# Chunked recurrent scan of one core: gram-by-value products added in PSUM within the scan, state update as one 128-row matmul

## The chip, the cores and the metric

The kernel runs on one core of one Trainium2 chip. The metric is the time of one execution on the device in microseconds (us). A core has a matrix engine (TensorE, PE in the profile; its weight loads are listed apart as PEld), a vector engine (VectorE, DVE), a scalar engine (ScalarE, ACT), GpSimd (POOL) and SyncE (SP), which here issues DMAs. The engines run their own instruction lists and meet only at semaphores.

## What is computed

The program is a whole network of two blocks; nearly all of it is untouched here. The part that matters is the recurrence of the first block's even mixer: eight heads of 64, a 64x64 state for each head, run over 512 tokens (256 of the context, then 256 of the latents) forwards and once more backwards.

```python
def _rwkv7_scan(S0, r, w, k, v, kk, a):
    def step(S, inp):
        r_t, w_t, k_t, v_t, kk_t, a_t = inp
        sa = jnp.einsum('bhvk,bhk->bhv', S, kk_t)
        S = (S * w_t[:, :, None, :] - sa[..., None] * (kk_t * a_t)[:, :, None, :]
             + v_t[..., None] * k_t[:, :, None, :])
        return S, jnp.einsum('bhvk,bhk->bhv', S, r_t)
...
    yf_c, Sf_c = _rwkv7_scan(S0, r_c, wf_c, k_c, v_c, kk_c, a_c)
    yb_c, Sb_c = _rwkv7_scan(S0, *_flip_seq(r_c, wb_c, k_c, v_c, kk_c, a_c))
    yf_l, _ = _rwkv7_scan(Sf_c, r_l, wf_l, k_l, v_l, kk_l, a_l)
    yb_l, _ = _rwkv7_scan(Sb_c, *_flip_seq(r_l, wb_l, k_l, v_l, kk_l, a_l))
```

## The kernel before

`rwkv_chunks_stage(net, d)` is one stage of the program, run for the forward direction (d=0) and then for the backward direction (d=1); all engines meet where a stage begins and where it ends. The 512 tokens are cut into 8 chunks of 64 tokens, taken in 4 pairs. The eight heads stand as (t, o): t counts four column groups, o the lower or upper 64 partitions. A matmul of one head and one chunk is 64 rows by 64 columns, so that two heads, or four quadrants of the array, can be at work at a time. In float32 each matmul leaves two records in the trace. With b and k the scaled update and key vectors, kk and r the readers, and v the values, a chunk's solved values u come from u = inverse x (state x kk + gram(k, kk) x v); the chunk's output is state x r + gram(k, r) x v - gram(b, r) x u, and the new state is the decayed old state + k x v - b x u.

The stage has these parts, in each engine's order of instructions:

- **Products per pair** (`products`, L3172 to L3189). PE makes the grams of a pair, the first level of the triangular inverse, and eight transposes that turn b into bank 6 and k into bank 7 (L3189). DVE masks the grams into the buffer RING (L3344, L3349), POOL begins the inverse (L3304) and masks a level (L3298), and ACT copies the turned tokens out of the banks in `copy_tokens` (L2848), four copies of 64x256 for b and then four for k. PE waits for these copies before it turns the next pair.
- **Level 0.** For each pair PE multiplies the masked gram(k, kk) by the values (16 matmuls, `across`, L3199) and ACT copies the result in three copies (L3322, twice L3324) over that gram in RING.
- **Levels 1 to 5 of the inverse**, one Fori loop of PE. In each of the five passes PE makes `across` products for the four pairs (L3199), ACT copies them out (L3322, L3324), PE multiplies again (L3231, L3232), DVE subtracts into the inverse (L3358, and L3362 for decays in the first passes) and POOL masks the next level (L3298).
- **The scan over chunks j = 0..7**, the only part in which each step needs the one before. PE: state x kk (L3249), state x r into the output bank (L3257), k x v in two halves (L3240), inverse x right-hand side (L3264), v x gram into a value bank (L3270), b x (-u) (L3283), and gram x (-u) into the output bank (L3287). DVE adds the level-0 product to the right-hand side (L3367), decays the state (L3374), adds k x v (L3379; L3377 a copy for j = 0) and adds b x (-u) (L3381), on which PE's next chunk waits (`state_ready`). Then it adds the output: L3387 for d=0, where ACT has copied the value bank (L3332), L3389 and L3391 for d=1. ACT copies -u (L3328).

For j = 0 the state is zero: PE's L3264 reads the level-0 product in RING, without DVE. DVE reaches its part of the scan only after its last L3358 of level 5, since it runs its list in order.

## Time and profile before

| what | us |
|---|---|
| median of 3 runs | 2006.39 |
| the three runs | 2005.78, 2006.39, 2009.97 |
| the profiled execution, its own time | 2003.86 |
| span of that execution in the trace | 2002.0 |

The trace covers the span; 1.86 us of the profiled execution lie around it. A trace row gives the start in the span, the length, the engine, the line, the operation, the tiles (out<-in), the shape and the number of records that are put together. What stands in square brackets is how long the engine sat idle before the row and what ended that idle time; "issue" is idle time in which it waited for nothing that the profile shows. The two stages stand at 315 to 409 us (d=0) and 433 to 525 us (d=1) of the span: the products at their start, the level loop in the middle (to 382 in d=0), the scan at the end.

### The profile page before, as it was taken

How to read it: one execution, taken by the hardware profiler on the slowest of the kernel's cores; microseconds unless marked ns; L12 is line 12 of the kernel's file. 1: busy time of each engine (PE TensorE's matmuls, PEld its weight loads, DVE VectorE, ACT ScalarE, POOL GpSimd, SP SyncE). 2: the span in 40 equal slices, each digit the busy share in tenths (PEclk: the TensorE clock that was granted, in tenths of full speed). 3: DMA queues.
4: the chain of work that ended last, by engine and by line, in shares of the span. 5: the costliest groups of instructions: out<-in, count | busy, mean ns of one | idle time of the engine just before them, and what ended most of it. 6: DMA issues, size and time to landing. Idle time of an engine off the chain costs nothing. (4 is left out here: it accounts for less than half of the span.)

```text
span 2002.0 us, 42924 instructions
## 1 busy us (share of the span) xinstructions
PE 1849.9 (92%) x18352; PEld 1619.1 (81%) x18352; DVE 1252.0 (63%) x2170; ACT 858.9 (43%) x1588; POOL 289.3 (14%) x341
## 2 busy tenths in 40 slices
PE   7999887878899999999999699999789999889997
PEld 5787546857588888888878699999589999679997
DVE  4574786676657523543766778745668756677753
ACT  4321566446334211221537445534654345564432
POOL 0201203314040000013002111012030012021001
PEclk8999888979999999999999899999899999999998
DMA  9752750020523232322420356554135465225543
GB/s 323 208 175 84 255 188 3 2 65 2 163 76 100 85 105 84 105 85 85 147 64 1 100 178 188 188 185 155 43 127 190 148 190 190 85 85 190 190 153 100
DMA packets 248982, 254.68 MB, mean 127 GB/s; under 512 B 6914, under 2 KB 247186, under 8 KB 248690
## 3 DMA queue, kind: packets, MB, share of 16 engines
q1 hardware_dynamic: 239214, 242.85, 37.9%
q10 hardware_dynamic: 8740, 8.51, 1.3%
q8 instruction: 121, 1.98, 0.4%
q0 software_dynamic: 864, 0.98, 0.3%
q14 instruction: 43, 0.35, 0.1%
HBM read 251.28 MB, written 1.05 MB: 126 GB/s over the span
## 5 line engine op out<-in xcount | busy, mean ns | idle before, releaser
L529 DVE TENSOR_TENSOR RING_rounded<-RING,SC_rounded 128x1024 fp32r<-128x1024 f32 (+2 forms) x390 | 462.1, 1227 | 229.9 <-ACT SC_rounded L522 229.4
L549 PE MATMUL bank<-OT_rounded,SC_rounded 128*128 128x256 f32 (+1 forms) x1808 | 575.7, 318 | 14.5 <-DVE HT_rounded L1115 6.8
L550 PE MATMUL bank<-HT_rounded,SC_rounded 128*128 128x256 f32 (+1 forms) x1808 | 570.8, 316 | 0.0
L551 PE MATMUL bank<-OT_rounded,RING_rounded 128*128 128x256 f32 (+1 forms) x1808 | 569.2, 315 | 0.0
L522 ACT ACTIVATE SC_rounded<-RING 128x1024 fp32r<-128x1024 f32 (+2 forms) x390 | 372.6, 1006 | 331.2 <-DMA RING<-in_l_mlp_w 184.1
L549 PEld LDWEIGHTS bank<-OT_rounded,SC_rounded 128*128 128x128 f32 x1808 | 343.5, 190 | 43.8 <-DVE HT_rounded L1115 7.6
L551 PEld LDWEIGHTS bank<-OT_rounded,RING_rounded 128*128 128x128 f32 x1808 | 342.8, 190 | 25.5
L550 PEld LDWEIGHTS bank<-HT_rounded,SC_rounded 128*128 128x128 f32 x1808 | 342.9, 190 | 21.7
L549 PE MATMUL bank<-PT_rounded,SC_rounded 128*128 128x256 f32 (+1 forms) x896 | 277.6, 310 | 5.1 <-DVE RING_rounded L529 5.1
L550 PE MATMUL bank<-PT_rounded,SC_rounded 128*128 128x256 f32 (+1 forms) x896 | 276.7, 309 | 0.0
L551 PE MATMUL bank<-PT_rounded,RING_rounded 128*128 128x256 f32 (+1 forms) x896 | 276.0, 308 | 0.0
L549 PEld LDWEIGHTS bank<-PT_rounded,SC_rounded 128*128 128x128 f32 x896 | 168.5, 188 | 17.0 <-DVE RING_rounded L529 6.3
L551 PEld LDWEIGHTS bank<-PT_rounded,RING_rounded 128*128 128x128 f32 x896 | 168.3, 188 | 10.7
L550 PEld LDWEIGHTS bank<-PT_rounded,SC_rounded 128*128 128x128 f32 x896 | 168.4, 188 | 9.5
L550 PE MATMUL bank<-OT_rounded,SC_rounded 128*128 128x256 f32 (+1 forms) x336 | 101.2, 301 | 0.0
L549 PE MATMUL bank<-HT_rounded,SC_rounded 128*128 128x256 f32 (+1 forms) x272 | 84.3, 310 | 13.4 <-DVE OT_rounded L1468 5.5
L796 DVE SCALAR_TENSOR_TENSOR XT<-bank,MOD,XT 128x256 f32<-128x256 f32 x48 | 21.3, 479 | 112.6 <-PE bank L551 112.6
L551 PE MATMUL bank<-HT_rounded,RING_rounded 128*128 128x256 f32 (+1 forms) x272 | 83.1, 306 | 0.0
L3358 DVE TENSOR_TENSOR SC<-SC,bank 128x512 f32<-128x512 f32 (+1 forms) x80 | 50.9, 681 | 35.6 <-PE bank L3232 35.1
L776 ACT ACTIVATE PT<-bank 128x512 f32<-128x512 f32 x32 | 18.9, 598 | 123.6 <-PE bank L551 123.6
L838 DVE TENSOR_TENSOR PT<-PT 128x512 f32<-128x512 f32 x32 | 22.1, 690 | 74.7 <-ACT PT L776 74.7
L550 PEld LDWEIGHTS bank<-OT_rounded,SC_rounded 128*128 128x128 f32 x336 | 64.8, 193 | 2.2
(570 smaller groups left out, 2805.9 us busy)
## 6 DMA issues: line engine op xcount, KB each, us to landing
RING<-in_l_mlp_w SPq DMA_DIRECT2D x64, 1024.0 KB, 5.3
RING<-in_w_ffn_in SPq DMA_DIRECT2D x44, 1024.0 KB, 5.1
RING<-in_l_mod_w SPq DMA_DIRECT2D x32, 1024.0 KB, 5.5
RING<-in_l_w_in SPq DMA_DIRECT2D x25, 1024.0 KB, 6.3
RING<-in_w_ffn_out SPq DMA_DIRECT2D x16, 768.0 KB, 4.8
RING<-in_w_in SPq DMA_DIRECT2D x10, 1024.0 KB, 5.2
RING<-in_w_ffn_out SPq DMA_DIRECT2D x16, 640.0 KB, 4.3
PT<-in_l_mod_w SPq DMA_DIRECT2D x8, 1024.0 KB, 10.4
```

The costliest lines, as they stand in the source:

```text
L522: act.activation(net.high4(s, m)[:, 0:self.w.kts[s], :], net.ring_half(net.RING, s, m, self.w.kts[s]), ACT.Copy).then_inc(self.high_ready, 1)
L529: net.nc.vector.tensor_tensor(low, whole, net.high4(s, m)[:, 0:self.w.kts[s], :].bitcast(F32), ALU.subtract).then_inc(self.split_ready, 1)
L549: net.nc.tensor.matmul(bank[:, tokens], high, x_high, start=start, stop=False)
L550: net.nc.tensor.matmul(bank[:, tokens], high, x_low, start=False, stop=False)
L551: return net.nc.tensor.matmul(bank[:, tokens], low, x_high, start=False, stop=stop)
L776: act.activation(hidden.whole[:, 2 * q + m, :], part.bank(q, m)[:, :], ACT.Relu).then_inc(part.taken, 1)
L796: return nc.vector.scalar_tensor_tensor(into, bank[:, tokens], net.MOD[:, gate + tile, j:j + 1], into, ALU.mult, ALU.add)
L838: link(nc.vector.tensor_tensor(whole, whole, whole, ALU.mult))
L3358: nc.vector.tensor_tensor(inv, inv, bank, ALU.subtract).then_inc(doubled, 1)
```

## The change

Level 0 is gone: its 64 matmuls and ACT's 12 copies. In its place `from_values(j + 1)`, which PE runs in the scan behind inverse x right-hand side of chunk j, starts the accumulation of the next chunk in PSUM: gram x v into bank 0, where state x kk is then added, and v x gram into the next output bank, where state x r and gram x (-u) are then added. DVE only copies the finished right-hand side out of bank 0. For j = 0 as well the right-hand side is now copied by DVE.

The state's update becomes one matmul for each head with 128 rows: b and k of a head are kept above one another (`tokens[o]`, filled by `copy_turned`, which needs both banks), and -u and v above one another in a new buffer `updates` (two of them, in PT). ACT writes one half of -u and DVE the other; POOL copies the values into it one chunk ahead. The separate k x v product, its sum on DVE and the value bank are gone; for d=1 one add of the output is gone, and for d=0 ACT copies the output bank.

```diff
-        self.btok, self.ktok = self.bd, self.kd
+        self.tokens = [self.bd, self.kd]
...
+        self.updates = [net.PT[:, n, :].rearrange("p (o t m) -> p o t m", o=2, t=4) for n in (30, 31)]
...
+def copy_turned(act, tokens, bank, cp, swap):
+
+    by_head = bank[:, :].rearrange("p (t o m) -> p t o m", t=4, o=2)
+    for q in range(2):
+        for o in range(2):
+            last = act.activation(tokens[o][half(1 - o if swap else o), :, 2 * cp + q, :], by_head[half(q), :, o, :], ACT.Copy)
+    return last
...
-            for x, cp in enumerate(pairs):
-                pe.wait_ge(*read_last[x][0])
-                pe.wait_ge(*read_last[x][1])
-                across(x, cp, lambda c, q, t, o: mem.gram[half(1 - o), c, 1, t, 0, :],
-                       lambda c, q, t, o: mem.vtok[half(1 - o), t, c, :])
+            pe.wait_ge(gram_masked, 16)
+            pe.wait_ge(first_masked, 8)
+            pe.wait_ge(tok_copied, 8)
...
+            def from_values(j):
+                c = chunks[j]
+                for t, o in heads:
+                    last = nc.tensor.matmul(net.ps[0][half(1 - o), at(t)], mem.gram[half(1 - o), c, 1, t, 0, :],
+                                            mem.vtok[half(1 - o), t, c, :], start=(t == 0), stop=(j == 0),
+                                            skip_group_check=True)
+                    if t == 3 and o:
+                        last.then_inc(values_ready, 1)
+                    nc.tensor.matmul(out_bank(j)[half(o), at(t)], mem.vtok[half(1 - o), t, c, :],
+                                     mem.gram[half(1 - o), c, 1, t, 1, :], start=(t == 0), stop=False, skip_group_check=True)
...
+                else:
+                    pe.wait_ge(doubled, inverted(1))
+                    from_values(0)
+                pe.wait_ge(rhs_copied, j + 1)
...
+                    from_values(j + 1)
+                pe.wait_ge(updates_set, j + 1)
+                pe.wait_ge(u_copied[0], j + 1)
+                pe.wait_ge(u_copied[1], j + 1)
                 if j < 7:
                     for t, o in heads:
-                        last = nc.tensor.matmul(net.ps[2][half(o), at(t)], mem.btok[half(o), t, c, :],
-                                                mem.minus_u[half(o), t, :], start=True, stop=True)
+                        last = nc.tensor.matmul(net.ps[2][half(o), at(t)], mem.tokens[o][:, t, c, :], update[:, o, t, :],
+                                                start=True, stop=True)
...
             for n, cp in enumerate(pairs):
-                for b, (bank, of) in enumerate(((net.ps[6], mem.btok), (net.ps[7], mem.ktok))):
-                    act.wait_ge(tok_turned, 2 * n + b + 1)
-                    copy_tokens(act, of, bank, cp, b == 1).then_inc(tok_copied, 1)
-            for lv in range(N_LEVELS + 1):
+                act.wait_ge(tok_turned, 2 * n + 2)
+                for b in range(2):
+                    copy_turned(act, mem.tokens, net.ps[6 + b], cp, b == 1).then_inc(tok_copied, 1)
+            for lv in LV:
...
-                act.activation(mem.minus_u.rearrange("p t m -> p (t m)"), net.ps[1][:, 0:256], ACT.Copy,
-                               scale=-1.0).then_inc(u_copied, 1)
+                act.activation(mem.updates[j % 2][half(0), 0].rearrange("p t m -> p (t m)"), net.ps[1][half(0), 0:256],
+                               ACT.Copy, scale=-1.0).then_inc(u_copied[0], 1)
...
+                nc.vector.tensor_copy(mem.rhs.rearrange("p t m -> p (t m)"), net.ps[0][:, 0:256]).then_inc(rhs_copied, 1)
...
+                nc.vector.tensor_scalar(mem.updates[j % 2][half(1), 1].rearrange("p t m -> p (t m)"), net.ps[1][half(1), 0:256],
+                                        -1.0, None, ALU.mult).then_inc(u_copied[1], 1)
```

How this stands in the engines' lists, at the three places that the prediction speaks of. First ACT, from the last token copies of the stage to its first copies of the levels; `tok_turned` counts the turned banks and `y_ready` the `across` products. Before:

```order
L2848 ACTIVATE PT<-bank 64x4x64 [waits rwkv_chunks0_tok_turned]
L2848 ACTIVATE PT<-bank 64x4x64 x3
L2848 ACTIVATE HT<-bank 64x4x64 [waits rwkv_chunks0_tok_turned]
L2848 ACTIVATE HT<-bank 64x4x64 x3
L3322 ACTIVATE RING<-bank 128x4x64 [waits rwkv_chunks0_y_ready]
```

and after:

```order
L2849 ACTIVATE PT<-bank 64x4x64 [waits rwkv_chunks0_tok_turned]
L2849 ACTIVATE HT<-bank 64x4x64
L2849 ACTIVATE PT<-bank 64x4x64
L2849 ACTIVATE HT<-bank 64x4x64
L2849 ACTIVATE PT<-bank 64x4x64
L2849 ACTIVATE HT<-bank 64x4x64
L2849 ACTIVATE PT<-bank 64x4x64
L2849 ACTIVATE HT<-bank 64x4x64
L3326 ACTIVATE PT<-bank 128x256 [waits rwkv_chunks0_y_ready]
```

One wait, for both banks, stands where there was one for each bank, and the copies into RING are not there. Second, DVE from its last subtraction of level 5 into the scan, where `kv_ready` is k x v, `values_ready` gram x v and `u_ready` inverse x right-hand side. Before:

```order
L3358 TENSOR_TENSOR SC<-SC,bank 64x2x256
L3377 COPY SC<-bank 128x256 [waits rwkv_chunks0_kv_ready]
L3381 TENSOR_TENSOR SC<-SC,bank 128x256 [waits rwkv_chunks0_state_summed,rwkv_chunks0_dve_own]
L3387 TENSOR_TENSOR OT<-OT,bank 128x4x64 [waits rwkv_chunks0_values_copied,rwkv_chunks0_out_ready]
L3367 TENSOR_TENSOR SC<-RING,bank 128x256 [waits rwkv_chunks0_rhs_ready]
```

and after:

```order
L3362 TENSOR_TENSOR SC<-SC,bank 64x2x256
L3370 COPY SC<-bank 128x256 [waits rwkv_chunks0_values_ready]
L3376 TENSOR_SCALAR PT<-bank 64x256 [waits rwkv_chunks0_u_ready]
L3385 COPY SC<-bank 128x256 [waits rwkv_chunks0_state_summed]
L3370 COPY SC<-bank 128x256 [waits rwkv_chunks0_rhs_ready]
```

Behind the last subtraction stands now the copy of the first right-hand side, on which PE's inverse product of chunk 0 waits. Third, PE in one chunk of the scan. Before:

```order
L3264 MATMUL bank<-SC 64x64 [waits rwkv_chunks0_rhs_added]
L3264 MATMUL bank<-SC 64x64 x7
L3240 MATMUL bank<-SC,HT 64x64 x4
L3270 MATMUL bank<-RING,SC 64x64 x8
L3283 MATMUL bank<-SC,PT 64x64 [waits rwkv_chunks0_u_copied]
L3283 MATMUL bank<-SC,PT 64x64 x7
```

and after, where L3244 and L3249 go on alternating, eight of each, and so do the two forms of L3285, four of each:

```order
L3271 MATMUL bank<-SC 64x64 [waits rwkv_chunks0_rhs_copied]
L3271 MATMUL bank<-SC 64x64 x7
L3244 MATMUL bank<-SC,RING 64x64 [waits rwkv_chunks0_out_taken]
L3249 MATMUL bank<-RING,SC 64x64
...
L3285 MATMUL bank<-PT 64x64 [waits rwkv_chunks0_u_copied1,rwkv_chunks0_u_copied0,rwkv_chunks0_updates_set]
L3285 MATMUL bank<-PT,HT 64x64
```

Between the inverse product and the update stand now the 16 products of the next chunk, and the update waits for three semaphores where it waited for one.

## Rows read from the trace of the kernel before

**Rows 1.** The page, first part: busy us of each engine, share of the span, instructions.

```profile
PE 1849.9 (92%) x18352; PEld 1619.1 (81%) x18352; DVE 1252.0 (63%) x2170; ACT 858.9 (43%) x1588; POOL 289.3 (14%) x341
```

**Rows 2.** Windows: length, busy PE, PEld, DVE, ACT, POOL, granted clock, DMA share, GB/s.

```profile
382.00:409.00 27.00, 23.66 (x772) 21.60 (x768) 13.98 (x36) 5.76 (x15) 0.00 (x0) 1.00 0.01 4
349.00:352.40 3.40, 3.40 (x130) 3.40 (x134) 1.52 (x3) 2.23 (x6) 3.17 (x6) 0.50 0.00 0
```

**Rows 3.** The timeline of ACT from token copies to level 1, d=0.

```profile
324.20 1.55 ACT L2848 ACTIVATE PT<-bank 64x256 f32<-64x256 f32 x4 [0.74 <-PE bank L3189]
...
333.51 1.55 ACT L2848 ACTIVATE HT<-bank 64x256 f32<-64x256 f32 x4
335.08 0.39 ACT L3322 ACTIVATE RING<-bank 128x256 f32<-128x256 f32 x1
...
339.84 0.39 ACT L3322 ACTIVATE PT<-bank 128x256 f32<-128x256 f32 x1
```

**Rows 4.** The timeline of PE: turned tokens, level 0's last pair, level 1's first.

```profile
323.50 0.66 PE L3189 MATMUL bank<-CONST,PT 128*128 128x128 f32 x4
324.00 0.60 PE L3189 MATMUL bank<-CONST,HT 128*128 128x128 f32 x4
...
335.20 0.69 PE L3199 MATMUL bank<-SC,RING 64*64 64x64 f32 x32 [0.99 <-ACT HT L2848]
336.47 0.69 PE L3199 MATMUL bank<-SC 64*64 64x64 f32 x32 [0.58 <-ACT RING L3324]
```

**Rows 5.** The timeline of PE in passes 1, 2 and 5 of the level loop.

```profile
344.54 0.27 PE L3231 MATMUL bank<-PT,SC 64*64 64x64 f32 x1 [1.16 <-issue]
...
348.23 0.27 PE L3231 MATMUL bank<-SC 64*64 64x64 f32 x1 [1.60 <-issue]
...
348.94 3.65 PE L3199 MATMUL bank<-SC 64*64 64x64 f32 x128 [0.36 <-issue]
...
372.86 2.39 PE L3199 MATMUL bank<-SC 64*64 64x64 f32 x125 [0.22 <-DVE SC L3358]
...
465.47 0.21 PE L3231 MATMUL bank<-SC 64*64 64x64 f32 x1 [1.86 <-issue]
```

**Rows 6.** The timeline of DVE from level 5 into the scan, d=0.

```profile
376.32 5.70 DVE L3358 TENSOR_TENSOR SC<-SC,bank 64x512 f32<-64x512 f32 x8 [1.84 <-PE bank L3232]
381.95 0.41 DVE L3377 COPY SC<-bank 128x256 f32<-128x256 f32 x1
382.39 0.42 DVE L3381 TENSOR_TENSOR SC<-SC,bank 128x256 f32<-128x256 f32 x1
```

**Rows 7.** The timeline of PE over one chunk of the scan, d=0.

```profile
386.68 0.51 PE L3249 MATMUL bank<-SC,PT 64*64 64x64 f32 x10 [0.22 <-DVE SC L3381]
...
387.88 0.68 PE L3264 MATMUL bank<-SC 64*64 64x64 f32 x16 [0.16 <-DVE SC L3367]
...
388.63 0.63 PE L3270 MATMUL bank<-RING,SC 64*64 64x64 f32 x16
389.05 0.68 PE L3283 MATMUL bank<-SC,PT 64*64 64x64 f32 x16
...
390.41 0.30 PE L3249 MATMUL bank<-SC,PT 64*64 64x64 f32 x3 [0.22 <-DVE SC L3381]
```

**Rows 8.** The timeline of DVE and ACT over the same chunk.

```profile
387.40 0.42 DVE L3367 TENSOR_TENSOR SC<-RING,bank 128x256 f32<-128x256 f32 x1 [0.47 <-PE bank L3249]
388.61 0.39 ACT L3328 ACTIVATE SC<-bank 128x256 f32<-128x256 f32 x1 [2.64 <-PE bank L3264]
389.84 0.42 DVE L3381 TENSOR_TENSOR SC<-SC,bank 128x256 f32<-128x256 f32 x1 [0.51 <-PE bank L3283]
```

**Rows 9.** The timeline of DVE: the last row of stage d=1.

```profile
524.61 0.42 DVE L3391 TENSOR_TENSOR OT<-OT,bank 128x256 f32<-128x256 f32 x1
```

**Rows 10.** The timeline of PE and PEld elsewhere: 128-row tiles of 64 columns, and what follows.

```profile
1121.05 1.09 PE L3951 MATMUL bank<-PT 128*64 128x128 f32 x16 [0.25 <-ACT PT L4019]
1122.08 0.22 PEld L3928 LDWEIGHTS bank<-RING 64*64 64x64 f32 x8 [0.17 <-issue]
```

More of the change, by code:

```diff
@@ L3233, in _ @@
                     last.then_inc(x_ready, 1)
[L3235 to L3242 removed]
+            def from_values(j):
[8 more added lines that the diff above has]
+                                     mem.gram[half(1 - o), c, 1, t, 1, :], start=(t == 0), stop=False, skip_group_check=True)
+            for j, c in enumerate(chunks):
+                out, update = out_bank(j), mem.updates[j % 2]
                 pe.wait_ge(doubled, inverted(j // 2))
@@ L3254, in _ @@
+                pe.wait_ge(rhs_copied, j + 1)
+                for t, o in heads:
+                    last = nc.tensor.matmul(net.ps[1][half(o), at(t)], mem.inv[half(1 - o), c, o, t, :],
+                                            mem.rhs[half(1 - o), t, :], start=True, stop=True)
+                last.then_inc(u_ready, 1)
+                if j < 7:
+                    if j:
+                        pe.wait_ge(out_taken, j)
                     else:
                         pe.wait_ge(doubled, inverted(2))
-                    for t, o in heads:
-                        nc.tensor.matmul(out[half(o), at(t)], mem.state[half(o), j % 2, t, :], mem.kr[half(o), t, c, 1, :],
-                                         start=(t == 0), stop=False, skip_group_check=True)
@@ L3289, in _ @@
                 last.then_inc(out_ready, 1)
-                if j == 0:
-                    pe.wait_ge(doubled, inverted(3))
-                    from_values()
         @st.gpsimd
@@ L3309, in _ @@
                     level(lv, x, cp)
+            for j, c in enumerate(chunks):
+                pool.wait_ge(*((x_ready, level_done(N_LEVELS, j)) if j < 2 else (out_ready, j - 1)))
+                for o in range(2):
+                    step = pool.tensor_copy(mem.updates[j % 2][half(1 - o), o], mem.vtok[half(1 - o), :, c, :])
+                step.then_inc(updates_set, 1)
         @st.scalar
@@ L3320, in _ @@
                     same, swapped = (net.ps[2 * x + q][:, 0:256].rearrange("p (t m) -> p t m", t=4) for q in range(2))
-                    first, second = [mem.gram[:, 2 * cp + q, 1, :, 0, :] for q in range(2)] if lv == 0 else mem.y[x]
+                    first, second = mem.y[x]
                     act.activation(first, same, ACT.Copy)
@@ new lines, in _ @@
+                old, new = (mem.state[:, (j + b) % 2] for b in range(2))
+                if 0 < j < 7:
+                    kept = link.later(nc.vector.tensor_tensor(new, old, carried(j - 1).unsqueeze(2).to_broadcast([P, 4, HALF]),
+                                                              ALU.mult))
+                dve.wait_ge(u_ready, j + 1)
+                nc.vector.tensor_scalar(mem.updates[j % 2][half(1), 1].rearrange("p t m -> p (t m)"), net.ps[1][half(1), 0:256],
+                                        -1.0, None, ALU.mult).then_inc(u_copied[1], 1)
@@ L3370, in _ @@
                 if j < 7:
-                    old, new = (mem.state[:, (j + b) % 2] for b in range(2))
-                    values, sums = (net.ps[n][:, 0:256].rearrange("p (t m) -> p t m", t=4) for n in (5, 2))
+                    sums = net.ps[2][:, 0:256].rearrange("p (t m) -> p t m", t=4)
+                    dve.wait_ge(state_summed, j + 1)
                     if j:
-                        link(nc.vector.tensor_tensor(new, old, carried(j - 1).unsqueeze(2).to_broadcast([P, 4, HALF]), ALU.mult))
@@ L3375, in _ @@
-                    dve.wait_ge(kv_ready, j + 1)
-                    if j == 0:
-                        link(nc.vector.tensor_copy(new, values))
-                    else:
-                        link(nc.vector.tensor_tensor(new, new, values, ALU.add))
-                    dve.wait_ge(state_summed, j + 1)
-                    nc.vector.tensor_tensor(new, new, sums, ALU.add).then_inc(state_ready, 1)
-                dve.wait_ge(out_ready, j + 1)
-                out = mem.out[:, :, c, :]
-                bank, values = (v[:, 0:256].rearrange("p (t m) -> p t m", t=4) for v in (out_bank(j), value_bank(j)))
@@ L3385, in _ @@
-                if d == 0:
-                    dve.wait_ge(values_copied, j + 1)
+                        link.until(kept)
+                        nc.vector.tensor_tensor(new, new, sums, ALU.add).then_inc(state_ready, 1)
+                    else:
+                        nc.vector.tensor_copy(new, sums).then_inc(state_ready, 1)
+                if d:
+                    out, bank = mem.out[:, :, c, :], out_bank(j)[:, 0:256].rearrange("p (t m) -> p t m", t=4)
+                    dve.wait_ge(out_ready, j + 1)
@@ L3387, in _ @@
                     nc.vector.tensor_tensor(out, out, bank, ALU.add).then_inc(out_taken, 1)
-                else:
-                    link(nc.vector.tensor_tensor(out, out, bank, ALU.add))
-                    dve.wait_ge(values_ready, j + 1)
-                    nc.vector.tensor_tensor(out, out, values, ALU.add).then_inc(out_taken, 1)
 def rwkv_finish_stage(net, mod, first_slot, last_slot, following):
```

64 lines of the change are left out of this document (17 added, 47 removed).

## The prediction

> **What bounds the kernel now.** The page's first part shows a program of 2002.0 us in which PE is busy 92% of the span [rows 1]; that average says nothing on the two stages touched here, which are some 185 us of it. In the scan PE is busy 23.66 of 27.00 us at full granted clock [rows 2], and yet it isn't the bound: this busy time holds work that could run at any time. So I read the timelines of one chunk instead and follow who waits for whom. From PE's state x kk at 386.68 to the next chunk's at 390.41 it is 3.73 us [rows 7]. Between lie: DVE's right-hand side 387.40, PE's inverse product 387.88, ACT's -u 388.61, PE's update 389.05, DVE's sum 389.84 to 390.26 [rows 7, 8], then PE again 0.15 later. Six links in a ring, and each has the one before as its releaser. Whatever stands between them on PE (k x v, v x gram) costs nothing as long as it ends before the next link.
>
> Ahead of the scan three things set the time. ACT copies tokens and then level 0 without a gap: tokens end at 335.06, level 0 runs 335.08 to level 1's first copy at 339.84, 4.76 us [rows 3]; PE's `across` waits for it [rows 4]. In the first pass of the level loop PE stands still for 1.16 and 1.60 us in d=0 and for 1.86 in d=1 with "issue" as the cause [rows 5]: the operands of that pair were there, so I read these as late instructions. And at the end of the loop DVE is the bound: eight subtractions from 376.32 to 382.02, behind them copy and add of state 1, ready at 382.81 [rows 6].
>
> **The change part by part.** All terms are for the profiled execution, 2003.86 us, of which the span is 2002.0; the median of the three runs is 2006.39, which is 2.53 more, and I add the sum to that.
>
> *Token copies.* ACT now waits for both banks. The first is turned by 324.20, 0.70 after 323.50 [rows 3, 4]; the second ends about 0.44 later (324.00 + 0.60, and the 0.04 by which the first bank's copy follows its turn). Before, the eight copies (1.55 + 1.55 and a gap, 3.12) began after the first bank and ended just before the next turn. With 0.44 added and PE's turn waiting for the last copy, each of the four rounds takes 0.44 more: 4 x 0.44 = 1.78, so the tokens end at about 336.84 and not at 335.06.
>
> *Level 0.* Its removal takes 4.76 us of ACT off the path. But level 1's `across` now waits for the tokens: 336.84, 0.12 to PE's start (as 335.20 follows 335.08 [rows 3, 4]), 0.73 from PE to ACT's first copy (as from 387.88 to 388.61 [rows 7, 8]): level 1's first copy at 337.69 against 339.84. That is 2.15 us, not 4.76, in each stage. PE waits longer there and has nothing else to do.
>
> *The late instructions.* Data 2.15 earlier helps only where the instructions are there too. From the end of one stall to the end of the next it is 348.23 - 344.54 = 3.69 us [rows 5], and I take that for the pace at which instructions of this code come. d=0 has two stalls of 1.38 on the mean: one I take to stay, so the gain is 2.15 - 1.38 = 0.8. d=1 has one, and level 0's instructions ahead of it are gone: I take the whole, 2.2. The bounds for each stage are 0.3 (both stalls grow by nearly what was saved) and 2.2; together 0.6 to 4.4, and I take **-3.0**.
>
> *Chunk 0.* Before, its inverse product read RING and all its work lay beside DVE's level 5; only copy and add stood behind (382.02 to 382.81 [rows 6]). Now DVE's copy of the right-hand side is first in its list behind the subtractions, and the whole chain is behind that: copy 0.41, 0.06 to PE, inverse to u 0.73, u copy 0.41, 0.13 to PE, update to DVE 0.72, copy 0.41 (durations and steps of [rows 6 to 8]), 2.87 in all, less 0.05 by which the records of two DVE instructions overlap (381.95 against 382.02): state 1 at 384.84, 2.03 later. Nothing hides this: the other engines have finished their levels, and d=1 is built alike. Bounds 1.8 to 2.3 for a stage; two stages **+4.06**.
>
> *One period of the scan.* The copy of the right-hand side takes 0.41 where the add took 0.42. -u is done by ACT and DVE at the same time, each half by 64 partitions: a token copy of that shape takes 1.55 / 4 = 0.39 [rows 3], the whole was 0.39 [rows 8], and DVE's I take as its copy, 0.41 [rows 6]; that is +0.02. PE's update waits for three semaphores, of which two come last: I add 0.08, half of the 0.14 to 0.16 between a DVE end and PE. DVE's wait for the sum loses its second semaphore: -0.06, as the 0.79 from 389.05 to 389.84 [rows 7, 8] against the 0.73 of the other PE-to-engine steps. POOL's copies of the values run a chunk ahead and k x v's add on DVE is gone; neither is in the ring. The 16 matmuls of `from_values` lie in PE between inverse and update, where 12 matmuls lay before. Those ran to 388.63 + 0.63 = 389.26, and the update began at 389.05 beside their tail [rows 7], which a 128-row tile may not do. 16 matmuls of `across` take 0.69 [rows 4]; from the end of the inverse product's issue, one record's 0.2 ahead of 388.56, they end at 389.05 to 389.25, and by its data the update could start at 389.13. So it is late by 0 to 0.1, and I take 0.06. Sum per period 0.02 + 0.08 - 0.06 + 0.06 = 0.10, bounds -0.05 and +0.40; six periods in two stages **+1.2**, and the last chunk, which has the wait on both u but no update, +0.08 x 2 = **+0.16**.
>
> *The 128-row update itself.* Before, 16 records of 64x64 took 0.68 [rows 7]. Elsewhere 16 records on 128-row tiles of 64 columns take 1.09 with 128 columns to move [rows 10]; with 64 to move the same must lie between 0.68 and 1.09, and nearer the first, as two neighbouring heads write different column halves. I take no cost, with +0.41 as the other end. What comes right after such tiles: PEld is idle for 0.17, cause "issue", before the first 64x64 weight load [rows 10]. In the new order that is the output product, off the ring, with 0.6 to spare. The other switch, into 128 rows, comes just before the update and is the rival below. The Trainium skill, page "TensorEngine Tiling (Array Packing)", section Tiling Modes, speaks against this change here: changing the tiling mode, not just the tile, drains the engine. This trace agrees in kind, with that 0.17 of idle weight loading; by the rule both switches of a chunk are paid in full, which is the time of the first rival.
>
> *The end of the stages.* d=1 ends with one add less on DVE, 0.42 at 524.61 [rows 9]: **-0.4**. d=0 ends with an ACT copy (0.39) in place of a DVE add (0.42): nothing.
>
> Sum: -3.0 + 4.06 + 1.2 + 0.16 - 0.4 = **+2.0 us**. The profiled execution would be 2005.9, the median **2008.4**.
>
> **The rivals.** First, *the mode switch on the ring* (slower): PE may not overlap the last `from_values` matmuls with the first 128-row weight load and then pays the drain, about the length of one 64x64 record, 0.22, and the idle 0.17: 0.39 more than hidden. With it the period grows by about 0.4 in place of 0.1, 14 updates x 0.39 = 5.5 in place of 1.2: +6.3, 2012.7. It decides once the first update starts more than 0.2 after the later of the two u copies. For it speaks the gap in [rows 10]; against it that the weight loads of [rows 7] and [rows 10] run ahead of the matmuls, so that a drain may be over when the u copies end.
>
> Second, *the levels keep the full saving*: the token rounds do not stretch, because the copies of the next round catch up, and the instructions come in time. Then level 1's first copy follows 335.08 by 0.12 and 0.73, 3.9 sooner than before in each stage, and with the period at its lower bound it is -7.8 + 4.06 - 0.4 + 0.16 - 0.6 = -4.6, 2001.8. Against it speaks that ACT has no slack in a token round [rows 3], and that the stalls are there with less haste already [rows 5].
>
> Third, *the clock*: after an idle PE the granted clock has fallen to 0.50, that is 1.2 of 2.4 GHz, in 349.0 to 352.4 [rows 2], and 128 records of `across` then took 3.65 where 125 took 2.39 later [rows 5]. PE will have nothing to do from the end of the last turn, 1.1 after its start, to the end of the copies, 1.14 + 3.12 after it: 3.2 us, where its idle here was 0.99 [rows 4]. If the low level falls into the first pass, where PE has the work, each stage loses 1.2 (what [rows 5] show for one such stretch): +2.4, 2010.8.
>
> Fourth, *the 128-row tiles do not run side by side*, so the change doesn't do what it says: the update takes the 0.41 of the other end longer in each of 14 chunks, 5.7 on top of the forecast: 2014.1. Against it speaks that those 16 records moved twice the columns in their 1.09 [rows 10].
>
> **How the numbers follow.** A measurement of this kernel can tell about 0.2%, 4.0 us, from no change, so faster is below 2002.4 and slower above 2010.4. The forecast has 0.59 (0.53 in the middle band, 0.06 above 2010.4 by the upper ends of ring and stalls), the mode switch 0.11 (slower), the full saving 0.14 (0.10 faster, 0.04 in the band), the clock 0.11 (0.055 to each of band and slower), tiles not side by side 0.05 (slower). Faster 0.10, same 0.62, slower 0.28. The range, 2003.0 to 2012.7, goes to the first rival on the upper side and leaves out most of the full saving and all of the fourth.
>
> **What would show it.** In the changed kernel's timeline: ACT's token copies start 1.14 after the turn and the rounds take 4.3; the first copy of level 1 follows the last token copy by 0.86; PE's "issue" idle in the first pass, 1 to 2 us in d=0 and near nothing in d=1; DVE's copy of the right-hand side right behind level 5 and the first state 2.8 later; a scan period of 3.83; the update starting within 0.2 of the u copies; granted clock 1.00 in the first pass. The forecast is wrong if the period leaves 3.70 to 3.95, since 12 periods multiply it, or if the first copy of level 1 comes within 1 us of where the tokens ended before.

## The result, and the profile of the changed kernel

The changed kernel is slower. Its median was 2014.89 us against 2006.05 for the kernel before in the same series; the ratio is 1.0046 with a 95% interval of 1.0035 to 1.0056, which is 7 to 11 us. A second series of the same kernel gave 1.0041 (1.0025 to 1.0056). The forecast was 2008.4 in a range of 2003.0 to 2012.7: the measured time lies above it, and the two stages hold most of the difference. The table has their lengths from PE's first record to the stage's end, worked out from the timelines of two profiled executions (the second one is described with the experiments); negative is less time than before.

| part, both stages together | forecast | first execution | second |
|---|---|---|---|
| stage's start to level 1's first ACT copy | -4.3 | -2.8 | -2.1 |
| pass 1 (to level 2's first copy) | +1.3 | +1.6 | +1.5 |
| passes 2 to 5 (to DVE's last subtraction) | 0 | +3.0 | +0.9 |
| from there to state 1 | +4.1 | +4.8 | +5.2 |
| six periods of the scan | +1.2 | +1.2 | +1.5 |
| the end of the stages | -0.2 | -0.2 | -0.2 |
| sum | +2.0 | +7.5 | +6.8 |

The stages are 98.06 and 95.45 us where they were 93.40 and 92.64 (96.58 and 96.28 in the second execution). The rest of the 8 to 9 us lies in work that wasn't changed, where one execution differs from the next by as much (the stage between the two takes 23.6 to 25.8 us in the profiles of the runs below); I draw nothing from it.

The rows that answer to [rows 3] and [rows 4], ACT and then PE, d=0 (columns as there):

```profile
333.72 0.38 ACT L2849 ACTIVATE HT<-bank 64x256 f32<-64x256 f32 x1
335.98 0.38 ACT L3326 ACTIVATE PT<-bank 128x256 f32<-128x256 f32 x1 [1.89 <-PE bank L3210]
```

```profile
334.80 3.68 PE L3210 MATMUL bank<-SC 64*64 64x64 f32 x125 [3.85 <-ACT HT L2849]
```

Tokens end at 334.10. Then PE, ACT and DVE stand still for 0.70 (POOL masks a level until 334.88), PE starts `across`, and ACT's first copy follows 1.18 later: 1.88 where the forecast had 0.86. The four products of `across` take 3.68 us, not some 2.4 as in [rows 5]. The windows of the changed kernel show the granted clock there (columns as in [rows 2]; level 1 of d=0, chunk 0 and scan of d=0, level 1 of d=1):

```profile
333.10:339.90 6.80, 4.95 (x171) 4.80 (x175) 0.00 (x0) 4.75 (x13) 5.38 (x9) 0.50 0.02 6
380.80:384.30 3.50, 3.50 (x88) 3.26 (x88) 0.85 (x2) 0.54 (x2) 0.13 (x1) 0.51 0.00 0
384.50:408.00 23.50, 21.01 (x690) 18.31 (x680) 10.06 (x25) 4.59 (x13) 4.42 (x12) 1.00 0.02 5
456.00:462.70 6.70, 4.91 (x180) 4.94 (x181) 0.00 (x0) 4.66 (x13) 5.49 (x9) 0.50 0.01 4
```

In d=0 the granted clock is 0.50, 1.2 of 2.4 GHz, where PE had just stood still: for 3.85 us ahead of level 1 and for 1.99 ahead of chunk 0 (and from 346.8 to 350.1, behind a stall of 1.80). In the scan it is 1.00. Ahead of chunk 0 of d=1 PE stood still for 2.15, and the clock stayed at 1.00. At level 1 of d=1 it is 0.50, but there the kernel before had 0.50 too; only in d=0 did it have the full clock at that place (level 1 of d=0, then of d=1):

```profile
339.84:348.90 9.06, 5.35 (x288) 4.75 (x288) 5.83 (x10) 4.57 (x12) 1.27 (x3) 1.00 0.01 4
454.90:461.60 6.70, 6.24 (x192) 5.64 (x188) 0.33 (x1) 6.43 (x18) 3.70 (x6) 0.50 0.01 2
```

The stalls of pass 1, which answer to [rows 5]:

```profile
342.14 0.21 PE L3237 MATMUL bank<-PT,SC 64*64 64x64 f32 x1 [0.76 <-issue]
346.10 0.21 PE L3238 MATMUL bank<-SC 64*64 64x64 f32 x1 [1.80 <-issue]
...
466.12 0.21 PE L3238 MATMUL bank<-SC 64*64 64x64 f32 x1 [1.32 <-issue]
```

Two in d=0 and one in d=1, as before; those of d=0 add up to 2.56, where it was 2.76. Chunk 0 (answers to [rows 6]), DVE, and PE's inverse product:

```profile
374.30 5.70 DVE L3362 TENSOR_TENSOR SC<-SC,bank 64x512 f32<-64x512 f32 x8 [1.95 <-PE bank L3238]
379.92 0.41 DVE L3370 COPY SC<-bank 128x256 f32<-128x256 f32 x1
381.18 0.43 DVE L3376 TENSOR_SCALAR PT<-bank 64x256 f32<-64x256 f32 x1 [0.85 <-PE bank L3271]
383.09 0.42 DVE L3385 COPY SC<-bank 128x256 f32<-128x256 f32 x1 [1.48 <-PE bank L3285]
...
380.38 0.51 PE L3271 MATMUL bank<-SC 64*64 64x64 f32 x10 [1.99 <-DVE SC L3370]
```

The chain stands behind the subtractions as forecast: copy, idle, -u, idle, state 1 at 383.51, which is 3.51 after 380.00 where it was 0.79 after 382.02. In d=1, where the clock stayed up there, it is 2.84.

One chunk of the scan (answers to [rows 7, 8]), PE and DVE, then PE's update by line (busy us, mean ns, idle before):

```profile
385.12 0.51 PE L3271 MATMUL bank<-SC 64*64 64x64 f32 x10 [0.25 <-DVE SC L3370]
385.85 0.43 DVE L3376 TENSOR_SCALAR PT<-bank 64x256 f32<-64x256 f32 x1 [0.45 <-PE bank L3271]
386.42 0.24 PE L3285 MATMUL bank<-PT 128*64 128x64 f32 x1 [0.15 <-DVE PT L3376]
387.14 0.42 DVE L3383 TENSOR_TENSOR SC<-SC,bank 128x256 f32<-128x256 f32 x1 [0.87 <-PE bank L3285]
387.71 0.51 PE L3259 MATMUL bank<-SC,PT 64*64 64x64 f32 x10
...
L3285 PE MATMUL bank<-PT,HT 128*64 128x64 f32 x8 | 0.7, 228 | 0.0
L3285 PE MATMUL bank<-PT 128*64 128x64 f32 x8 | 0.7, 224 | 0.2 <-DVE PT L3376 0.2
```

The update starts 0.14 after -u is complete, and DVE's sum follows 0.72 later, 0.07 sooner than before. The two halves of the array run side by side: both groups of eight records are busy 0.7 us over the same 0.7. The first two sums lie 4.05 apart (387.14 - 383.09); from then on it is 3.79 (3.95 for the last in d=0), where it was 3.73 and 3.83 was forecast.

### The profile page after: what moved, and what is told of

Read it like the earlier page. It is cut to its first block and busy times, and to the rows that moved or that the text cites. A ratio compares the mean times of both kernels' runs of the same rounds, so it can differ in the third digit from the quotient of the medians.

```text
span 2012.0 us, 42414 instructions
## 1 busy us (share of the span) xinstructions
PE 1852.1 (92%) x18128; PEld 1619.3 (80%) x18128; DVE 1248.9 (62%) x2158; ACT 849.0 (42%) x1564; POOL 300.9 (15%) x373
```

## Experiments

Each ran beside the kernel before. "Pass 1" is level 1's first copy to level 2's first copy, d=0 / d=1: 10.27 / 9.68 before, 12.11 / 9.39 changed (11.86 / 9.60 the second time).

### Waits by pair (e1_wait_by_pair)

```diff
-            pe.wait_ge(gram_masked, 16)
-            pe.wait_ge(first_masked, 8)
-            pe.wait_ge(tok_copied, 8)
+            read_last = [(gram_masked, 14), (gram_masked, 16), (first_masked, 8), (tok_copied, 8)]
...
+                    pe.wait_ge(*read_last[x])
                     pe.wait_ge(level_ready, level_at)
```

> The changed kernel, but PE's three waits ahead of the level loop stand inside it, one for each pair, so that only the fourth pair waits for all token copies. Theory (the early wait and the idle PE behind it ate the saving of level 0): level 1's first ACT copy follows the last token copy within 0.1 us instead of 1.88, PE has no idle of 3.85 there, the granted clock in the first pass is 1.00; from the stage's start to level 2's first copy 2 to 4 us less in each stage, whole time 4 to 7 us less than the changed kernel. Rival (late instructions in the first pass decide): level 1's first copy comes 1.8 earlier, but level 2's first copy stays within 0.5 us of the changed kernel's 35.74 (d=0) and 32.92 (d=1) after the stage's start, whole time within 1 us.

Measured: 1.0005 (0.9994 to 1.0017) of the kernel before, some 8 us less than the changed kernel's 1.0046, where 4 to 7 were expected. ACT and PE:

```profile
333.40 0.38 ACT L2849 ACTIVATE HT<-bank 64x256 f32<-64x256 f32 x1
333.81 0.38 ACT L3325 ACTIVATE PT<-bank 128x256 f32<-128x256 f32 x1
```

```profile
330.56 1.72 PE L3210 MATMUL bank<-SC 64*64 64x64 f32 x96
334.89 0.69 PE L3210 MATMUL bank<-SC 64*64 64x64 f32 x32 [2.61 <-POOL SC L3296]
```

Three pairs' `across` now run beside the token copies, the fourth waits for POOL's mask, and level 1's first copy follows the last token at once. Pass 1 fell to 10.62 / 7.91, and level 2's first copy comes 3.3 and 2.6 sooner than in the changed kernel: within the theory's 2 to 4, not the rival's 0.5. The stages are 93.90 and 93.46. Only the fourth pair needs the wait for the tokens, because its products go into banks 6 and 7, out of which ACT copies them; by the ratios this gave back the most of the single edits, but its interval overlaps that of the decays' move below. One part of the theory failed: in d=0 the clock was at 0.50 here too, after PE's 2.61 of waiting, and pass 1 was 1.5 shorter all the same:

```profile
336.30:343.00 6.70, 6.05 (x207) 5.67 (x199) 5.43 (x9) 2.17 (x6) 1.84 (x4) 0.50 0.03 6
```

### PE kept busy in that wait (e2_fill)

```diff
+            for _ in range(4):
+                nc.tensor.matmul(net.ps[0][:, :], ident, net.SC[:, 4096:4608], start=True, stop=True)
             pe.wait_ge(tok_copied, 8)
```

> The changed kernel with four matmuls of 128x128 by 512 columns, whose result nobody reads, in PE's wait ahead of level 1. They add work and take no wait away. Theory (the granted clock falls after PE's idle of 3.85 us): the idle shrinks to under 1 us, the granted clock over the first pass is 1.00, the 128 matmul records of across take 2.4 to 2.8 us and not 3.7, level 1's first copy to level 2's first copy goes from 12.11 (d=0) to 10 to 10.5; whole time 1 to 4 us less. Rival (the clock is chance or the loss is late instructions): that stretch stays at 12 +-0.5 us, whole time within 1 us or longer.

Measured: 1.0031 (1.0019 to 1.0043). The window and the stalls of d=0:

```profile
337.10:343.90 6.80, 5.80 (x203) 3.95 (x205) 0.00 (x0) 4.68 (x13) 5.57 (x9) 1.00 0.02 4
```

```profile
342.71 0.39 PE L3210 MATMUL bank<-SC 64*64 64x64 f32 x10 [1.00 <-issue]
346.40 0.21 PE L3239 MATMUL bank<-PT,SC 64*64 64x64 f32 x1 [1.50 <-issue]
350.37 0.21 PE L3240 MATMUL bank<-SC 64*64 64x64 f32 x1 [1.87 <-issue]
```

The clock stays at 1.00, and pass 1 is 11.60 / 9.15: only 0.5 and 0.2 less. What the clock gave, the stalls took (1.00, 1.50 and 1.87 for 0.76 and 1.80; in d=1 0.89 and 1.60 for 1.32). Here the rival on late instructions is nearer. The four matmuls took 3.67 us and outlasted the wait, so that the first copy came 1.96 behind the tokens. The two stages together take 192.90, against 193.51 and 192.86 in the two executions of the changed kernel; the whole time is some 3 us less, with intervals that overlap. What the clock at level 1 is worth isn't shown beyond that.

### Instructions ahead of the loop (e9_shift_128, e6_half_block, e10_best_shift_128)

```diff
             pe.wait_ge(first_masked, 8)
+            for x in (0, 1):
+                for t, o in heads:
+                    for q in range(2):
+                        nc.tensor.matmul(net.ps[2 * x + q][half(o if q else 1 - o), at(t)], mem.gram[half(o), 2 * pairs[x] + q, 1, t, 0, :],
+                                         mem.vtok[half(o), t, 2 * pairs[x] + q, :], start=True, stop=True)
             pe.wait_ge(tok_copied, 8)
```

> The changed kernel with 32 matmuls of 64x64, of the kind of across (64 records, 64 weight loads), in PE's wait ahead of level 1; their result is not read. They take about 1.4 us of an idle of 3.85, so PE's wait ends where it did; the earlier run with 32 matmuls of the full array took up to 10 us there and answered nothing. Theory (instructions come in blocks of about 256, fetched when PE gets to the block before, and not while it waits): the block ends in the level loop lie 128 instructions earlier, so the stalls of the first pass (after 28.88 and 31.83 in d=0, 29.24 in d=1, from the stage's start) come after other matmuls, and level 1's first copy to level 2's first copy changes by 0.8 to 2 us, up or down, in at least one stage (12.11 and 9.39 now). Rival (not instructions but data or clock set this stretch): within 0.5 us in both stages, with the gaps at the same matmuls.

Measured: pass 1 fell to 9.22 / 8.57, that is by 2.6 to 2.9 and by 0.8 to 1.0, where 0.8 to 2 was expected. The clock and the stalls of d=0:

```profile
338.25:347.47 9.22, 6.65 (x397) 6.26 (x392) 5.47 (x9) 4.57 (x13) 4.41 (x8) 1.00 0.03 7
```

```profile
341.62 0.27 PE L3242 MATMUL bank<-PT,SC 64*64 64x64 f32 x1 [0.93 <-issue]
345.30 0.27 PE L3242 MATMUL bank<-SC 64*64 64x64 f32 x1 [1.50 <-issue]
```

PE was given more to do and the pass got shorter. In d=0 the clock stayed up as well, but so it did with the four long matmuls, where the pass took 11.60; so 2.4 of the gain isn't the clock's, and the amount of instructions ahead matters. How, the instruction queue shows (the DMA view of the changed kernel from 328 to 335.9 and of the kernel before in the same place of its stage, 331 to 338.9):

```profile
DMA packets 0, 0.00 MB, mean 0 GB/s; under 512 B 0, under 2 KB 0, under 8 KB 0
```

```profile
q8 instruction: 2, 0.03, 1.7%
```

While PE stands at the wait, no packet comes; before, with level 0 to work on, two packets of 16 KB came there. In pass 1 the stalls follow the packets. In the changed kernel one starts between 339.8 and 339.9 and one between 343.3 and 343.4,

```profile
q8 instruction: 1, 0.02, 63.2%
q8 instruction: 1, 0.02, 87.6%
```

and the stalls of d=0 end at 342.14 and 346.10, 2.3 and 2.7 us later. In all profiles of this case, 57 "issue" stalls of 0.6 us or more stand in pass 1, and each ends 2.2 to 2.9 us after such a packet started.

The whole time of this run stayed at 1.0047 (1.0032 to 1.0062), although its two stages take 190.92, 2.6 and 1.9 less than the changed kernel's two executions. Pass 3 gave back a part: it took 10.85 / 11.96, with the clock at 0.50 for 3.4 and 6.8 us of it.

The first try at this, with full-array matmuls (e6_half_block), took PE 11.48 us in d=0 and 7.33 in d=1, outlasted the wait of 3.85 and so said nothing on the stalls (1.0075 of before):

```profile
335.02 11.48 PE L3218 MATMUL bank<-SC,CONST 128*128 128x64 f32 x64 [0.75 <-DVE SC L3355]
```

> The changed kernel with 32 short matmuls (128x128 by 64 columns, 64 records and 64 weight loads, result not read) in PE's wait ahead of level 1. Theory (PE's instructions come in blocks, the next is fetched when PE enters the one before, and the fetch stands still while PE waits): the places of the stalls in the first pass move by half a block, that is the pass has its stalls after other matmuls, and the fetches start 1 to 2 us sooner or one fetch fewer lies in the pass; level 1's first copy to level 2's first copy changes by 1 us or more against the run with four long matmuls (11.60 and 9.14). Rival (the stalls have to do with the clock or the data, not with the amount of instructions ahead): that stretch within 0.5 us of the run with four long matmuls, in both stages.

In the combination described below (0.9985), the same 32 matmuls of 64x64 (e10_best_shift_128) changed pass 1 by -0.3 / -0.6, where 0.8 to 2 was expected, and 16 of them (e11_best_shift_64) by +0.3 / -0.6. The whole times were 1.0012 (1.0001 to 1.0023) and 1.0004 (0.9993 to 1.0015): no gain, but 4 to 5 us more than the combination, of which the two stages hold 1.7 and 0.8 and the rest is not explained. The stalls can't be sized from the count of instructions alone. The full-array variant of the combination (e7_best_half_block, 1.0035) outlasts the wait as above.

> Waits by pair, chunk 0 by ACT and turning bank by bank (the combination, 0.9985 of the kernel before), with the same 32 matmuls of 64x64 ahead of the level loop, where PE has 2.6 us to spare. Theory: level 1's first copy stays within 0.3 us of 20.29 and 20.42; the stalls of the first pass (3.6 us in d=0, 2.3 in d=1) move and the stretch to level 2's first copy (11.65 and 11.64) changes by 0.8 to 2 us. Whole time 0.996 to 1.000 of the kernel before. Rival: within 0.5 us of the combination in both stretches.

### The loop's set-up ahead of the wait (e8_setup_first)

```diff
-            pe.wait_ge(gram_masked, 16)
-            pe.wait_ge(first_masked, 8)
-            pe.wait_ge(tok_copied, 8)
...
             pe.reg_mov(y_at, y_done(1, 0))
+            pe.wait_ge(gram_masked, 16)
+            pe.wait_ge(first_masked, 8)
+            pe.wait_ge(tok_copied, 8)
```

> The changed kernel with the three register moves of the level loop ahead of its three waits and not behind. Theory (0.7 us from the last token copy to PE's first across, where 0.12 was expected, is the loop's set-up behind the wait): level 1's first copy 0.2 to 0.5 sooner after the last token copy (1.89 to about 1.5), whole time 0 to 1 us less. Rival (the 0.7 is PE's start after a long wait): no difference.

Measured: the first copy came 1.74 and 1.61 after the last token copy, 0.15 and 0.27 sooner, where 0.2 to 0.5 was expected; 1.0033 (1.0021 to 1.0044), which can't be told from the changed kernel. The moves are the smaller part of the 0.70; the rest is not explained.

### Chunk 0 by ACT (e3_first_chunk_by_act)

```diff
+                if j == 0:
+                    act.wait_ge(values_ready, 1)
+                    act.activation(mem.rhs.rearrange("p t m -> p (t m)"), net.ps[0][:, 0:256], ACT.Copy).then_inc(rhs_copied, 1)
                 act.wait_ge(u_ready, j + 1)
...
+                if j == 0:
+                    act.activation(mem.updates[0][half(1), 1].rearrange("p t m -> p (t m)"), net.ps[1][half(1), 0:256],
+                                   ACT.Copy, scale=-1.0).then_inc(u_copied[1], 1)
```

DVE does both for j > 0 only.

> The changed kernel, but for chunk 0 ACT copies the right-hand side and both halves of -u, so that they don't wait for DVE's subtractions of level 5. Theory: state 1 is ready 0.8 to 1.0 us after DVE's last subtraction, where it was 3.52 (d=0) and 2.84 (d=1); each stage is 2.0 to 2.7 shorter, whole time 4.0 to 5.4 us less. Rival (PE's part of that chain is as late as DVE's, because it stands behind the level loop): under 1 us in each stage.

Measured: 1.0019 (1.0007 to 1.0031); the stages are 94.49 and 93.55. DVE's rows:

```profile
373.44 5.70 DVE L3368 TENSOR_TENSOR SC<-SC,bank 64x512 f32<-64x512 f32 x8 [1.97 <-PE bank L3238]
380.40 0.43 DVE L3393 COPY SC<-bank 128x256 f32<-128x256 f32 x1 [1.26 <-PE bank L3285]
```

State 1 is now 1.69 (d=0) and 1.34 (d=1) behind the subtractions: 1.8 and 1.5 less, not 2.7 and 2.0. A part of the rest is the rival's: PE makes gram x v of chunk 0 only behind its level loop (its last matmul ends at 377.55, and ACT copies it at 377.58), so the chain waits for PE; and ACT's two halves of -u now stand one behind the other, 0.38 each.

### Level 0 alone (e5_no_level0)

```diff
...
-            for x, cp in enumerate(pairs):
-                pe.wait_ge(*read_last[x][0])
-                pe.wait_ge(*read_last[x][1])
-                across(x, cp, lambda c, q, t, o: mem.gram[half(1 - o), c, 1, t, 0, :],
-                       lambda c, q, t, o: mem.vtok[half(1 - o), t, c, :])
...
-                    pe.wait_ge(y_copied, y_done(0, x))
+                    pe.wait_ge(*read_last[x][1])
...
-            for lv in range(N_LEVELS + 1):
+            for lv in LV:
...
```

> The kernel before without level 0 (the product of gram and values is left out: the scan reads the masked gram in its place), with its waits by pair kept in the level loop; nothing else changed. It gives what level 0 is worth alone. Theory (what follows level 0 is bound by late instructions in the first pass): level 1's first ACT copy comes 4.5 to 4.8 us sooner after the stage's start (24.41 to about 19.7 in d=0), but level 2's first copy only 1 to 3 us sooner; whole time 3 to 6 us below the kernel before. Rival (the whole saving of ACT reaches the end): 4.5 to 4.8 in each stage also at level 2, whole time 9 to 10 us below.

Measured: 0.9959 (0.9948 to 0.9971), 6 to 10 us less. Level 1's first copy came 4.5 and 4.7 sooner, level 2's 4.2 and 2.9, the stages' end 3.5 and 2.9. Neither expectation holds as written: two thirds of ACT's time reach the end. So removing level 0 was worth more than I gave it in this kernel, where the waits are by pair and three of the four `across` don't wait for the tokens.

### The decays out of passes 1 and 2 (e13_decays_ahead, e15_before_decays_ahead)

The second execution of the changed kernel had the clock at 1.00 in passes 2 to 5 of d=1 and they still took 31.87 us, not 30.15:

```profile
469.70:501.50 31.80, 24.84 (x1529) 23.64 (x1519) 25.26 (x40) 18.18 (x48) 18.23 (x29) 1.00 0.00 0
```

> The changed kernel once more, unedited, to see how far the lengths of its two stages vary from one profiled execution to the next (98.06 and 95.45 us in the first). Expected: each within 1 us of the first; the ratio to the kernel before 1.0035 to 1.0056.

The stage of d=0 was 1.5 us shorter, more than expected, that of d=1 0.8 longer; the ratio, 1.0041, was as expected. DVE's decays by source, before and changed (shortest, median, longest, in ns, of both stages):

```profile
L3362 DVE TENSOR_TENSOR PT<-PT,SC x14: 678/683/1121, 343.6 to 474.9; 128x512 f32<-128x512 f32 x14
```

```profile
L3366 DVE TENSOR_TENSOR PT<-PT,SC x14: 683/734/1127, 341.7 to 477.0; 128x512 f32<-128x512 f32 x14
```

In d=1 before, all seven took 0.68 to 0.69, 4.78 in all. In the changed kernel they took 6.11 and in its second execution 6.24. It is DVE on which PE waits in pass 3 (second execution, DVE and then PE):

```profile
476.26 0.86 DVE L3366 TENSOR_TENSOR PT<-PT,SC 128x512 f32<-128x512 f32 x1
477.04 1.27 DVE L3362 TENSOR_TENSOR SC<-SC,bank 128x512 f32<-128x512 f32 x2
478.24 1.12 DVE L3366 TENSOR_TENSOR PT<-PT,SC 128x512 f32<-128x512 f32 x1
...
478.44 0.69 PE L3210 MATMUL bank<-SC 64*64 64x64 f32 x32 [1.29 <-DVE SC L3362]
480.69 0.69 PE L3210 MATMUL bank<-SC 64*64 64x64 f32 x32 [1.55 <-DVE SC L3362]
```

Before, with the short decays of d=1, pass 3 had one such wait, of 1.10, and took 7.71; here it took 9.30. The edit:

```diff
             for lv in LV:
+                for j in range(2 * (lv - 2), min(2 * (lv - 1), 7)) if lv > 1 else ():
+                    kr = mem.kr[:, :, chunks[j + 1]].rearrange("p t n m -> p t (n m)")
+                    nc.vector.tensor_tensor(kr, kr, carried(j).unsqueeze(2).to_broadcast([P, 4, P]),
+                                            ALU.mult).then_inc(decayed, 1)
...
-                    j = 4 * (lv - 1) + x
-                    if j < 7:
...
```

> The changed kernel, but DVE's seven decays of kk and r stand two by two ahead of the subtractions of passes 2 to 5, where DVE waits some 1.8 us for PE, and no longer behind each subtraction of passes 1 and 2. Theory (in passes 1 and 2 the decays take 0.68 or 0.84 to 1.13 us, as POOL works at the same time or not, and put pass 2's last subtraction and so pass 3 off): level 3's first copy to level 4's first copy goes from 8.6 to 10.9 to 7.0 to 7.7 in both stages where the granted clock stays up, level 2's first copy to the last subtraction from 31.1 to 33.2 to 28.5 to 30.2; whole time 3 to 6 us less. Rival (pass 3 is put off by PE or ACT): under 0.5 us in each stage.

Measured: 1.0008 (0.9995 to 1.0021), 7 us less than the changed kernel, more than expected. Level 3's first copy to level 4's is 6.98 / 6.88, passes 2 to 5 are 29.09 / 28.92, and PE's waits of 1.29 and 1.55 are gone. The decays are longer, 13.42 in both stages for 11.69, but they lie where DVE had been idle, and the eight subtractions follow without a gap:

```profile
468.90 2.02 DVE L3358 TENSOR_TENSOR PT<-PT,SC 128x512 f32<-128x512 f32 x2
470.84 4.86 DVE L3366 TENSOR_TENSOR SC<-SC,bank 128x512 f32<-128x512 f32 x8
```

> The kernel before with the same move of the decays and nothing else. It tells how much of the 1.7 to 3.0 us by which passes 2 to 5 of d=1 are longer in the changed kernel is chance of where the decays fall: before, they were 0.68 each in d=1 (level 3's first copy to level 4's 7.71), in d=0 two took 1.03 and 1.12 (9.21). Theory: 1 to 2 us less in d=0, within 0.5 us in d=1, whole time 0.999 to 0.9995. Rival (each decay moved is a gain, whichever its length): 1 to 2.5 us less in both stages, 0.998.

The same move in the kernel before gave 0.9985 (0.9976 to 0.9994), passes 2 to 5 at 29.29 / 29.22 where they were 31.92 / 30.15: 2.6 and 0.9 less, nearer to the rival. So the decays cost both kernels time. In d=1 the move takes 4.2 and 3.0 off the two executions of the changed kernel and 0.9 off the kernel before; in d=0 it takes 2.8 and 2.0 off the changed kernel, much as the 2.6 before.

### The repairs together (e4_wait_first_banks, e14_best_decays_ahead)

Waits by pair, chunk 0 by ACT, and

```diff
-                if n:
-                    pe.wait_ge(tok_copied, 2 * n)
...
+                    if n:
+                        pe.wait_ge(tok_copied, 2 * n - 1 + b)
```

> The two edits above together (waits by pair; chunk 0 by ACT), and PE turns b's bank once its four copies are done, not all eight. Theory: 4 to 7 from the waits, 4.0 to 5.4 from chunk 0, and 0.44 for each of three token rounds in two stages, 2.6: 11 to 15 us less than the changed kernel, so 2 to 6 us below the kernel before. Rival (the gains overlap or come back as stalls in the first pass): at or above the kernel before.

Measured: 0.9985 (0.9975 to 0.9995), a little below the kernel before; the stages are 92.14 and 91.03. Tokens end 1.5 and 1.3 sooner than in the changed kernel. The gain on the changed kernel, some 12 us, is at the lower end of what was expected.

> Waits by pair, chunk 0 by ACT, turning bank by bank, and the decays ahead of passes 2 to 5. Theory: 3 to 6 us less than the combination without the decays' move (0.9985), that is 0.9955 to 0.997 of the kernel before. Rival: 0.998 to 0.999.

With the decays moved too: 0.9966 (0.9954 to 0.9978), 1999.62 us median, stages of 89.85 and 89.67, as expected. This version beats both kernels. But the decays' move also helps the kernel before: with it that kernel took 2002.68 in the same series (0.9985), so what the change itself is worth with its repairs is some 3 us, with intervals that just touch.

## Why the prediction was wrong, point by point

The stages grew by 7.5 and 6.8 us in the two executions where +2.0 was forecast. By the table, 1.5 and 2.2 of the difference lie ahead of level 1, 3.0 and 0.9 in passes 2 to 5, and 0.7 and 1.1 in chunk 0.

**Token copies** were right: ACT starts 1.13 after the turn and the rounds take 4.30, for 1.14 and 4.3.

**Level 0** is the first step that failed: the cost of the wait that replaces it. The term "336.84, 0.12 to PE's start, 0.73 from PE to ACT's first copy" had the wait that the change puts ahead of all pairs, but priced it as one hand-over. It was 0.70 and 1.18: the start after a long wait, of which the loop's set-up is 0.15 to 0.27 and the rest open, and `across` at half the clock (at the full clock, with the 32 short matmuls in d=0, ACT's copy came 0.75 after PE's start). That is 1.0 a stage. Above all I took the wait as given and didn't ask which pair needs it; waits by pair gave back some 8 us.

**Late instructions.** That they come late was right, and the packets on the instruction queue bear it out. That pass 1 grew by +1.6 and +1.5 for +1.3 is partly luck. I had one stall of d=0 stay and the one of d=1 go, with the clock up; but all three stayed, 2.56 in d=0 and 1.32 in d=1 for 2.76 and 1.86 before, and the growth is all in d=0 (+1.8 and +1.6, with -0.3 and -0.1 in d=1), where the clock at level 1 was at half and had been full before. With the clock up, the stalls took its place (e2_fill). Two of the prediction's own signs thus failed, the clock of 1.00 and the missing stall in d=1.

**Passes 2 to 5** had no term at all, and that is the second step that failed: the sum treats them as merely shifted, and I didn't ask what the shift does to the decays, which take 0.68 to 1.1 us. This cost 0.9 to 3.0, all of it in d=1 (31.87 and 33.16 for 30.15), the larger value with the clock at 0.50 for 3.4 us of pass 3. How much of it another execution of the kernel before would show isn't settled: its d=0 had slow decays too (31.92). The run without level 0, which has the same passes as the kernel before, took 32.64 and 30.14.

**Chunk 0** was right in mechanism and place. 2.84 in d=1 answers to the forecast's 2.82; in the three stages of the two executions where half the clock followed PE's idle of 2 us, it was 3.3 to 3.5, and the first period 4.05 to 4.23.

**The scan** came out as forecast, +0.06 a period for +0.10: DVE's half of -u takes 0.43 where ACT's whole took 0.39, the update starts 0.14 after -u where it was 0.05, and the sum comes 0.07 sooner. The 0.09 answers to the 0.08 forecast for the second wait, though no run tells that wait from the switch of tiling. The late tail of `from_values` cost nothing that the rows show.

**The rivals.** The mode switch on the ring cost at most the 0.09 just named, not 0.39: the update started 0.14 after its data, and elsewhere in the scan PE starts 0.06 to 0.15 after DVE. The Trainium skill, page "TensorEngine Tiling (Array Packing)", section Tiling Modes, says that changing the tiling mode drains the engine; no row here shows a price for it on the chain beyond that, as the matmuls ahead ended at 386.27, with -u complete at 386.28. The 128-row tiles did run side by side. Two thirds of level 0's time were there to be had (level 0 alone), but not with the early wait. The clock was at half in pass 1 in both stages, in d=1 as before the change; with it up, late instructions took back most of the gain there. It was also at half behind chunk 0 and in pass 3, where I hadn't looked.

**Small errors of the working.** Four rounds of 0.44 are 1.76, not 1.78; from the tokens' end to PE's start it is 0.14 (335.06 to 335.20), not 0.12; and [rows 7] list no weight loads, so that only [rows 10] speak for loads that run ahead. None of these moves the forecast by more than 0.1.

## What to carry to other kernels

When a phase is removed and its waits are gathered into one ahead of the next phase, as here, ask for each wait which of the following steps needs it, and put it there. A long wait can cost more than its length: here no packet came on the instruction queue meanwhile, the start behind it took 0.70, and the clock was at half after it. And side work of an engine, like the decays, is best put where that engine waits anyway: the move was worth 3 us in the kernel before and 7 in the changed one, nearly what the change had cost. Last, compare a repaired change with a kernel before that has those of the repairs that fit it.

## What the runs showed of the hardware

PE's granted clock fell to half also where PE had no idle time, in the run with 64 full-array records (d=0 of e6_half_block):

```profile
335.02:337.67 2.65, 2.65 (x24) 2.65 (x25) 0.00 (x0) 2.33 (x7) 2.65 (x3) 1.00 0.03 6
337.70:346.40 8.70, 8.70 (x42) 8.61 (x41) 0.00 (x0) 0.00 (x0) 0.50 (x1) 0.50 0.00 0
```

PE was busy for 2.65 us at 1.00 and then for 8.70 of 8.70 us at 0.50, so idle time alone isn't what lowers it; in d=1 of the same run the same matmuls ran at 1.00. And a decay on DVE, the same instruction on the same shape, took 0.68 or up to 1.14 us. In the 17 profiles of this case no decay took more than 0.69 while POOL stood still, and all 125 that took longer than 0.70 had POOL at work for a quarter of their time or more; yet of 124 with POOL at work throughout, 21 took 0.68 to 0.69. So POOL's work goes with the long decays, but doesn't by itself tell which is long.
